# Two transformer-like blocks in fp32: transposed input, first two key blocks in turns, packed parameters

**Profile.** One profiled execution on the slowest core, in us unless ns is written; L12 is line 12 of the kernel. 1 busy time (PEld: TensorE's weight loads), 2 busy tenths in 40 slices (PEclk: granted clock), 3 DMA queues, 4 the chain that ended last, 5 costly groups with the idle time before them and its releaser, 6 DMA issues.

```text
span 2537.2 us, 41222 instructions
## 1 busy us (share of the span) xinstructions
PE 2524.5 (100%) x14843; PEld 2298.3 (91%) x14843; DVE 1807.2 (71%) x2126; ACT 1332.2 (53%) x1598; POOL 78.1 (3%) x81
## 2 busy tenths in 40 slices
PE   9999999999999999999999999999999999999998
PEld 8899999999999999998989999999999898898997
DVE  7668877667666678866797666666889666575665
ACT  6547555444444455544675555555554444454444
POOL 1000020000000002200000000000100000000000
PEclk9999999999999999999999999999999999999999
DMA  7764666666666666776456666666666666666665
GB/s 233 211 197 150 207 199 199 205 195 204 201 200 201 201 200 196 220 217 191 153 188 202 202 203 200 199 198 203 194 199 221 209 200 203 203 199 201 197 207 166
DMA packets 462940, 505.83 MB, mean 199 GB/s; under 512 B 17963, under 2 KB 415544, under 8 KB 462712
## 3 DMA queue, kind: packets, MB, share of 16 engines
q1 hardware_dynamic: 461548, 502.83, 63.7%
q10 hardware_dynamic: 1292, 1.65, 0.2%
HBM read 502.31 MB, written 3.68 MB: 199 GB/s over the span
## 4 chain that ended last, share of the span: by engine, by line
PE 99%; DVE 0%; ACT 0%; issue 0%; POOL 0%; ACTq 0%; POOLq 0%; DVEq 0%
PE acc L599 53%; PE acc L601 26%; PE acc L615 6%; PE acc L617 6%; PE acc L616 6%; PE misc L746 0%; PE misc L867 0%; PE misc L731 0%; PE misc L648 0%; PE misc L700 0%; PE misc L748 0%; PE misc L853 0%; PE misc L838 0%; PE misc L846 0%; PE misc L668 0%
## 5 line engine op out<-in xcount | busy, mean ns | idle before, releaser
L1259 DVE TENSOR_TENSOR wsp<-raw,wsp 128x1024 fp32r<-128x1024 f32 x944 | 1160.8, 1241 | 511.1 <-ACT wsp L915 478.4
L599 PE MATMUL acc<-xs,wsp 128*128 128x512 f32 x4224 | 1390.3, 383 | 1.0 <-issue 1.0
L915 ACT ACTIVATE wsp<-raw 128x1024 fp32r<-128x1024 f32 x944 | 994.7, 1059 | 673.2 <-PE acc L601 412.3
L601 PE MATMUL acc<-xs,wsp 128*128 128x256 f32 x4224 | 1151.3, 273 | 0.0
L599 PEld LDWEIGHTS acc<-xs,wsp 128*128 128x128 f32 x4224 | 798.4, 189 | 112.8 <-issue 1.6
L601 PEld LDWEIGHTS acc<-xs,wsp 128*128 128x128 f32 x4224 | 810.9, 192 | 0.6
L599 PE MATMUL acc<-hs,wsp 128*128 128x512 f32 x1536 | 504.2, 382 | 0.0
L601 PE MATMUL acc<-hs,wsp 128*128 128x256 f32 x1536 | 418.7, 273 | 0.0
L599 PEld LDWEIGHTS acc<-hs,wsp 128*128 128x128 f32 x1536 | 290.3, 189 | 40.4
L601 PEld LDWEIGHTS acc<-hs,wsp 128*128 128x128 f32 x1536 | 294.9, 192 | 0.0
L926 ACT ACTIVATE corr<-acc 128x512 f32<-128x512 f32 x203 | 121.3, 598 | 286.1 <-PE acc L601 285.8
(11 more groups left out here) (242 smaller groups left out, 1469.0 us busy)
## 6 DMA issues: line engine op xcount, KB each, us to landing
raw<-in_w_in SPq DMA_DIRECT2D x224, 512.0 KB, 4.5
raw<-in_mlp_w_up SPq DMA_DIRECT2D x128, 512.0 KB, 4.1
raw<-in_mlp_w_down SPq DMA_DIRECT2D x128, 512.0 KB, 4.6
raw<-in_w_mlp_up SPq DMA_DIRECT2D x128, 512.0 KB, 3.9
raw<-in_w_mlp_down SPq DMA_DIRECT2D x128, 512.0 KB, 4.4
raw<-in_gla_w_in SPq DMA_DIRECT2D x96, 512.0 KB, 4.3
raw<-in_gla_w_out SPq DMA_DIRECT2D x32, 512.0 KB, 4.4
raw<-in_w_out SPq DMA_DIRECT2D x32, 512.0 KB, 4.2
```

What stands on the lines that cost most here:

```text
L599: pe.matmul(bank(g, j), w_part(0, slot)[:, t, cols], taking_turns(x[:, k0 + k]), start=start, stop=False, skip_group_check=True)
L601: ins = pe.matmul(acc[:, g, j, 1], w_part(1, slot)[:, t, cols], taking_turns(x[:, k0 + k, 0]), start=False, stop=stop, skip_group_check=True)
L915: act.activation(w_part(0, slot), raw[:, slot], ACT.Copy).then_inc(hi_done, 1)
L1259: dve.tensor_tensor(w_part(1, slot), raw[:, slot], w_part(0, slot).bitcast(F32), ALU.subtract).then_inc(lo_done, 1)
```

**Timings so far.**

| | before |
|---|---|
| time, median of 3 runs | 2539.24 us (2538.81 to 2540.82) |
| profiled execution: time, span | 2539.22 us, 2537.2 us |
| TensorE matmul busy | 2524.5 us (100% of the span) |
| weight loads on TensorE | 2298.3 us (91%) |
| VectorE busy | 1807.2 us (71%) |
| ScalarE busy | 1332.2 us (53%) |
| GpSimd busy | 78.1 us (3%) |
| DMA | 505.83 MB, mean 199 GB/s |
| split of one unit, mean | ScalarE 1059 ns (L915), VectorE 1241 ns (L1259) |
| share of TensorE in the chain that ended last | 99% |

**Reference program.**

```python
def _rmsnorm(x, g):
    xf = x.astype(jnp.float32)
    y = xf * lax.rsqrt(jnp.mean(xf * xf, axis=-1, keepdims=True) + EPS)
    return (y * g.astype(jnp.float32)).astype(x.dtype)

def _gla_mixer(h, w_in, w_gate_up, b_gate, o_norm, w_out):
    proj = h @ w_in
    q, k, v, r, g_low = jnp.split(
        proj,
        [GLA_KEY_WIDTH, 2 * GLA_KEY_WIDTH, 2 * GLA_KEY_WIDTH + GLA_VAL_WIDTH,
         2 * GLA_KEY_WIDTH + 2 * GLA_VAL_WIDTH], axis=-1)
    log_a = jax.nn.log_sigmoid((g_low @ w_gate_up + b_gate).astype(jnp.float32)) / GLA_GATE_TEMP
    ...

def first_block(x, gla_norm, ...):
    h = x
    h = h + _gla_mixer(_rmsnorm(h, gla_norm[j]), ...)
    h = h + _sq_relu_mlp(_rmsnorm(h, mlp_norm[i]), mlp_w_up[i], mlp_w_down[i])
    return _rmsnorm(h, final_norm)
```

**Modification.** x is handed over a second time, transposed (`xt`), and loaded straight into the tile `xres` with features on partitions; the transposes of x and the copies of them into `xres` are gone. The token rows are still loaded, later, for the squares alone. The units of the first two key blocks are loaded and multiplied in turns, by rows of the weights: unit (0, block 0), (0, block 1), (1, block 0) and so on; the first unit is loaded and split in halves. The gate columns and the parameters are handed over in the layout of their tiles, one load each (the first gain apart), and the parameters' transposes are gone. ScalarE and VectorE get a new order of splits, squares and evacuations; GpSimd's large memsets wait until the second unit is split.

```diff
@@ -113,6 +113,14 @@
     b = np.where(n < exact, n, np.minimum(large, NBUCKET - 1))
     b = np.where(dist < 0, NBUCKET, b)
     return (np.arange(NBUCKET + 1)[:, None] == b[None, :]).astype(np.float32)
+
+
+def packed_rows(inputs):
+
+    par = np.zeros((P, 2 * P), np.float32)
+    for name, (r, k) in ROWS.items():
+        par[:, r:r + k] = inputs[name].reshape(k, P).T
+    return par
 
 
 def build(nc, a, out, scratch):
...
@@ -430,21 +439,35 @@
                 load(w, UK * P * u, col, rnd, u)
 
 
-        def parameters(names):
-            for name in names:
-                r, k = ROWS[name]
-                sp.dma_start(stage[r % P:r % P + k, r // P], a[name].rearrange("(r p) -> r p", p=P)).then_inc(par_landed, 16)
-
-        for q in range(4):
-            cols = slice(q * UK * P, (q + 1) * UK * P)
-            sp.dma_start(xtok[:, :, cols], a["x"][:, cols].rearrange("(j p) n -> p j n", p=P)).then_inc(x_landed[q], 16)
-            load(a["gla_w_in"], UK * P * q, KEYW, 0, q)
-        sp.dma_start(wg_raw[:], a["gla_w_in"][:, 2 * KEYW + 2 * VALW:].rearrange("(t p) n -> p t n", p=P)
-                     ).then_inc(wg_landed, 16)
-        others = list(ROWS)[1:]
-        for u in range(4):
-            load(a["gla_w_in"], UK * P * u, KEYW + NB, 1, u)
-            parameters(others[4 * u:4 * u + 4])
+        def features(q, k, n):
+            src = a["xt"][k * P:(k + n) * P].rearrange("(k p) t -> p k t", p=P)
+            sp.dma_start(xres[:, k:k + n], src).then_inc(x_landed[q], 16)
+
+        def first_keys(u, g):
+            load(a["gla_w_in"], UK * P * u, KEYW + g * NB, (2 * u + g) // SLOTS, (2 * u + g) % SLOTS)
+
+        def token_rows(j):
+            sp.dma_start(xtok[:, j], a["x"][j * P:(j + 1) * P]).then_inc(rows_landed[j], 16)
+
+        half = a["gla_w_in"][0:UK * P, KEYW:KEYW + NB].rearrange("(t p) n -> p t n", p=P)
+        features(0, 0, 2)
+        sp.dma_start(raw[:, 0, 0:2], half[:, 0:2]).then_inc(half_landed, 16)
+        features(1, 2, 2)
+        sp.dma_start(raw[:, 0, 2:4], half[:, 2:4]).then_inc(raw_landed[0], 16)
+        first_keys(0, 1)
+        features(2, 4, 4)
+        first_keys(1, 0)
+        first_keys(1, 1)
+        features(3, 8, 4)
+        first_keys(2, 0)
+        first_keys(2, 1)
+        features(4, 12, 4)
+        first_keys(3, 0)
+        token_rows(0)
+        first_keys(3, 1)
+        token_rows(1)
+        sp.dma_start(wg_raw[:], a["wg"].rearrange("p (t n) -> p t n", t=KT)).then_inc(wg_landed, 16)
+        sp.dma_start(par[:, KT:2 * P], a["par"][:, KT:2 * P]).then_inc(par_landed, 16)
         sp.wait_ge(wgu_clear, 1)
         for k in range(4):
             sp.dma_start(wgu_raw[32 * k:32 * k + RANK], a["gla_w_gate_up"]).then_inc(wg_landed, 16)
...
@@ -560,6 +583,7 @@
                     pool.wait_ge(ssq_done, 15)
                     pool.tensor_tensor(ssq[:], ssq[:], sq[:, :, 0], ALU.add).then_inc(ssq_done, 1)
             if norm == 0:
+                pool.wait_ge(lo_done, 2)
                 pool.memset(wgs[:].bitcast(F32), 0.0).then_inc(zero_done, 1)
                 pool.memset(wgu_raw[:], 0.0).then_inc(wgu_clear, 1)
                 own.done(pool.memset(table[:], NEG))
...
@@ -646,43 +668,39 @@
         pe.wait_ge(const_done, 2)
         for k in range(8):
             pe.matmul(flat[1][:, 0:P], ident[:], ones[:], start=True, stop=True, skip_group_check=True)
-        pe.wait_ge(gain_landed, 16)
-        pe.transpose(M[3][:, 0, 0:KT], stage[0:KT, 0], ident[0:KT, 0:KT]).then_inc(par_mm, 1)
-
-        def inputs(u):
-
-            for i in ((0, 1, 2, 3, 4, 5), (6, 7), (), ())[u]:
-                if i % 2 == 0:
-                    pe.wait_ge(x_landed[i // 2], 16)
-                if i == 3:
-                    pe.wait_ge(par_done, 1)
-                if i >= 4:
-                    pe.wait_ge(split_done, i - 3)
-                    if i % 2 == 0:
-                        pe.wait_ge(x_kept_act, i // 2 - 1)
-                    else:
-                        pe.wait_ge(x_kept, (i - 3) // 2)
-                for t in range(2):
-                    for j in range(TT):
-                        k = 2 * i + t
-                        ins = pe.transpose(M[i % 4][:, t, j * P:(j + 1) * P], xtok[:, j, k * P:(k + 1) * P], ident[:])
-                ins.then_inc(x_mm, 1)
+        def first_keys():
+
+            for u in range(4):
+                for g in range(2):
+                    n = 2 * u + g
+                    slot = n % SLOTS
+                    for t in range(UK):
+                        k = UK * u + t
+                        if t == 0:
+                            if n == 0:
+                                pe.wait_ge(lo_half, 1)
+                            else:
+                                pe.wait_ge(lo_done, n + 1)
+                        if t == 2 and n == 0:
+                            pe.wait_ge(lo_done, 1)
+                        if t % 2 == 0:
+                            pe.wait_ge(split_done, k // 2 + 1)
+                        for j in range(2):
+                            cols = slice(j * P, j * P + P)
+                            pe.matmul(bank(g, j), w_part(0, slot)[:, t, cols], taking_turns(xs[:, k]), start=(k == 0),
+                                      stop=False, skip_group_check=True)
+                            ins = pe.matmul(acc[:, g, j, 1], w_part(1, slot)[:, t, cols], taking_turns(xs[:, k, 0]),
+                                            start=False, stop=(k == KT - 1), skip_group_check=True)
+                    ins.then_inc(unit_used, 1)
 
         def first_norm():
 
             pe.wait_ge(diag_ready, 1)
-            pe.wait_ge(x_kept, 4)
-            pe.wait_ge(x_kept_act, 4)
             pe.wait_ge(const_done, 2)
             for j in range(TT):
                 ins = pe.matmul(M[0][:, 0, j * P:(j + 1) * P], ones[:], h[:, 0, j * P:(j + 1) * P], start=True, stop=True,
                                 skip_group_check=True)
             ins.then_inc(norm_mm, 1)
-
-            pe.wait_ge(par_landed, 16 * (len(ROWS) - 1))
-            pe.wait_ge(split_done, PAIRS)
-            pe.transpose(M[3][:, 0, 0:ROWS_A], stage[0:ROWS_A, 0], ident[0:ROWS_A, 0:ROWS_A])
-            pe.transpose(M[3][:, 1, 0:ROWS_B], stage[0:ROWS_B, 1], ident[0:ROWS_B, 0:ROWS_B]).then_inc(par_mm, 1)
 
         def relative_positions():
 
...
@@ -758,12 +776,16 @@
                           skip_group_check=True).then_inc(onorm_mm, 1)
 
         def straight(name, i, b, rnd, g):
-            mid = first_norm if (name, i) == ("gk", 1) else None
-            before = inputs if (name, i) == ("gk", 0) else None
+            if name == "gk" and i < 2:
+                if i:
+                    first_keys()
+                    first_norm()
+                    hooks(name, i)
+                return
             if name == "gv":
                 values(b, rnd, g, PAIR0["x1"], mid=relative_positions if i == 0 else None)
                 return
-            gemm(b, units_of(rnd, 0, 4), g, xs, split_upto(PAIR0["x1"]), mid=mid, before=before, mid_unit=3)
+            gemm(b, units_of(rnd, 0, 4), g, xs, split_upto(PAIR0["x1"]))
             hooks(name, i)
 
         straight_walk(GLA_A, straight)
...
@@ -975,37 +997,52 @@
             act.wait_ge(rstd_done, 3)
             act.activation(rtmp[:], rstd[:], ACT.Sqrt, scale=1.0 / D, bias=cst[:, 0:1]).then_inc(std_done, 1)
 
-        act.dma_start(stage[0:KT, 0], a["gla_norm"].rearrange("(r p) -> r p", p=P)).then_inc(gain_landed, 16)
+        act.dma_start(par[:, 0:KT], a["par"][:, 0:KT]).then_inc(gain_landed, 16)
         act.wait_ge(const_done, 4)
         act.activation(xsum[:, 0:1], cst[:, 0:1], ACT.Copy)
-        act.wait_ge(par_done, 1)
-        for i in range(PAIRS):
-            act.wait_ge(x_mm, i + 1)
-            for j in range(2):
-                ins = act.activation(xs[:, 2 * i + j, 0], M[i % 4][:, j], ACT.Copy, scale=prm("gla_norm", 2 * i + j))
-            ins.then_inc(hi_ready, 1)
-            if i % 2 == 0:
-                split_hi(0, i // 2)
-            else:
-                act.wait_ge(split_done, i)
-                act.activation(xres[:, 2 * i - 2:2 * i], M[(i - 1) % 4], ACT.Copy).then_inc(x_kept_act, 1)
-
-        def first_evac(g):
+        def high(q, *pairs):
+            act.wait_ge(x_landed[q], 16)
+            for i in pairs:
+                for k in (2 * i, 2 * i + 1):
+                    ins = act.activation(xs[:, k, 0], xres[:, k], ACT.Copy, scale=prm("gla_norm", k))
+                ins.then_inc(hi_ready, 1)
+
+        act.wait_ge(gain_landed, 16)
+        high(0, 0)
+        act.wait_ge(half_landed, 16)
+        act.activation(w_part(0, 0)[:, 0:2], raw[:, 0, 0:2], ACT.Copy).then_inc(hi_half, 1)
+        high(1, 1)
+        act.wait_ge(raw_landed[0], 16)
+        act.activation(w_part(0, 0)[:, 2:4], raw[:, 0, 2:4], ACT.Copy).then_inc(hi_done, 1)
+        split_hi(0, 1)
+        high(2, 2, 3)
+        split_hi(0, 2)
+        split_hi(0, 3)
+        high(3, 4, 5)
+        split_hi(1, 0)
```

(144 more changed lines are left out.)

**Effect.** The edit hardly moved the run time (+0.20%).

The changed kernel takes 2544.92 us (2543.81 to 2545.67), against 2539.20 of before in the same comparison: ratio 1.0020, 95% interval 1.0013 to 1.0026. It is 5.7 us slower. The profiled execution took 2543.84 us with a span of 2541.8, 4.6 us longer than the span of before. The value blocks, which follow the start, begin at 64.70 us in place of 60.08: the whole 4.6 us of the trace is lost ahead of them.

The account below looks back on a forecast made before the run. TensorE was taken to bound the start: key blocks end some 4 us earlier, but late norm and gate inputs put the gate product near 35.0 us, about 0.5 us later than before. Forecast 2539.5 us, range 2535.5 to 2543.5.

Parts of the forecast that it names:

- The key blocks end earlier: First two key blocks on TensorE: start near 7 us, end near 30 us instead of 33.85, some 4 us of gain.
- two small stalls: Within the key blocks on TensorE: two small stalls, allowed for in the estimated end near 30 us.
- this gain is eaten by the wait for the norm's and the gate's inputs: Before norm and gate product: inputs come last, so the product starts near 35.0 us, about 0.5 us later than before.
- the start sets the total: First 38 us: all behind is TensorE's chain, so what the start gains or loses, the total gains or loses.
- The landing: Load of the third key block's first unit: lands after 9.4 MB, near 27.4 us, at some 389 GB/s.
- The clock: TensorE before the norm: idles some 3 us; no slower clock behind it was priced.
- The prediction's slow case: Transfers at only 260 GB/s: unit lands at 38.5 us, gate product near 46, time 2551 us; slower overall given 0.11.
- The upper bound: Whole kernel: top of the predicted range 2535.5 to 2543.5 us.

**Why the prediction was wrong.**

The main cause of the slowdown: the change makes ScalarE split the first unit of the third key block before it squares the second half of the token rows, and that unit lands only at 30.1 us. Its split starts at 30.2; the matmuls of the norm start 5.3 us behind that and those of the 16 gate columns (the gate product) 7.1 us, TensorE idles 5.25 us, and its clock falls. With the two splits alone moved behind the norm and the gate columns, and every transfer left as it was, the unit still landed at 30.0 us, the gate product started at 31.73 in place of 37.34, and the kernel took 2538.91 us, where the changed one takes 2544.92 and the one of before, beside it, 2540.11.

What held:

- The key blocks end earlier. The prediction said near 30 us in place of 33.85; the trace has 30.27. The way there was partly luck: the prediction allowed for two small stalls, while in the trace the first six pairs of key matmuls took about 4 us, at half pace, in place of 2. In a run with 21 matmuls of ones put ahead of the norm the first pairs ran at full pace, TensorE then waited 1.00 us for a split, and the blocks ended at 29.85.
- That this gain is eaten by the wait for the norm's and the gate's inputs, by way of ScalarE's order. From the unit's landing to the gate product the prediction had 27.4 to 35.0, 7.6 us; the trace has 30.20 to 37.34, 7.1 us.
- That the start sets the total. In the profiled executions the value blocks begin 4.6 us later, and the span is 4.6 us longer.

What failed, two terms of the sum that led from the landing of that unit to the end:

- The landing. The prediction took the unit to be there when the 9.4 MB up to its end had passed, 0.7 MB by 5 us and 389 GB/s from there: 27.4 us. It landed at 30.1, and ScalarE began its split at 30.2, 2.8 us later than predicted. The rate held up to 25 us: the slices of the changed kernel add up to 8.6 MB, the prediction's rate to 8.5. Behind that three slices at 229 to 288 GB/s, in and just behind which the loads of the gate's columns and weights landed (25.8 to 29.1 us), put the 9.4 MB off to 28.3 us, 0.9 us late. The other 1.9 us, up to ScalarE's start, are those in which bytes of later loads passed too: by 30.0 us the slices add up to 10.0 MB, 0.6 more than stand ahead of and in the unit. That the later loads took their share from this one is argued, from that sum and from the next unit's load, which was issued 0.5 us behind and landed 1.3 us behind it. Two runs show that this landing sets the chain: with half the bytes of the token rows ScalarE started the split 2.0 us earlier and the product followed 2.0 us earlier; with the unit's load issued ahead of the gate's weights both came 0.9 us earlier. In all six traces with ScalarE's order of the change the split starts between 28.16 and 31.07 us, and the product 7.1 to 7.2 us behind it.
- The clock, which the prediction did not price at all, though it foresaw "some 3 us" of idle TensorE; the trace has 5.25. The granted clock fell from 1.00 to 0.50 while TensorE waited, and the gate product took 5.61 us in place of 3.92. With those 21 matmuls filling the gap the product started at the same time, at a granted clock of 1.00, and took 3.92 again. The Trainium skill, page "TensorE: Matmul & The Clock Gate", Part 1 on the HAM clock gate, says that the array's clock is throttled by default and that activity releases it; the trace agrees, at 0.50 behind the idle stretch and 1.00 with the stretch filled. Ten matmuls of ones, which left 3.59 us idle, did not keep it there: 0.50.

The sum by the traces: the product starts 2.92 us later (37.34 against 34.42) and runs 1.69 us longer, together 4.6 us, the difference of the spans. For these two the prediction had 0.5 us and nothing: it missed 2.3 us by the landing (2.8 us late, the chain behind it 0.5 us shorter) and 1.7 us by the clock. The medians differ by 5.7 us, 1.1 more; the profiled execution was one of the quickest of the changed kernel (2543.84, lowest 2543.81). Its mean granted clock was 0.998, as in all six runs that took 2543.81 to 2545.03; the ten with 0.997 took 2544.46 to 2545.67. So part of the 1.1 us goes with a lower clock; in which stretch isn't shown.

The prediction's slow case, transfers at 260 GB/s for the whole stretch and 2551 us, was not what happened. The upper bound, 2543.5 us, was passed by two errors of the same sign: a landing put at the passing of its bytes, and a wait priced at its length alone.

The other parts of the change don't carry the loss. The second load of the input costs by its place: 2.1 MB more lie ahead of the unit, but with the norm's work ahead of the split the same bytes cost nothing that shows (2538.91 us against 2540.11 of before). The wait of GpSimd's memsets made no difference to the time: without it 2544.98 us.

**What to carry to other kernels.**

When the front of a kernel is made faster, follow every input of the next stage to its engine queue: work that runs in order stands behind whatever load the instruction ahead of it waits for, so what the next stage needs belongs ahead of splits for the stage after it. Price a gap of some microseconds on TensorE twice, by its length and by the slower clock behind it: here 1.7 us on a 3.9 us product. And a load has not landed when the bytes up to its end could have passed: here 0.6 MB of later ones went by first, and the unit came 1.9 us behind that point.

**What the runs showed of the hardware that was not expected.**

The clock's price depends on what is under way when it is low. With the unit's load issued earlier the product began 0.9 us sooner, but ran 6.41 us in place of 5.61 and ended within 0.1 us of where it had ended. The clock was low from about 34.9 to 41.8 us there, by the shares of these two windows (0.94 and 0.74, with 0.50 between them), and from about 34.1 to 41.0 in the changed kernel. So 5.3 us of the product ran at the low level in place of 3.6. When the clock fell, TensorE had been at work again since 34.62 us:

```profile
34.50:35.00 0.50, 0.38 (x3) 0.38 (x4) 0.23 (x2) 0.50 (x2) 0.00 (x0) 0.94 0.35 119
...
41.50:42.00 0.50, 0.50 (x4) 0.36 (x3) 0.50 (x1) 0.00 (x0) 0.00 (x0) 0.74 0.03 10
```

A granted clock of 1.00 in the windows says nothing of the start of the program: the first clock record in the trace of the changed kernel stands at 10.2 us, and for the time ahead of it the windows print 1.00. The lengths tell what the level was. Ten matmuls of ones behind the key blocks took 2.40 us, 0.24 each, while eight of the same form at the start took 3.79 us, 0.47 each. The key matmuls, too, follow in pairs 0.64 us apart at first, and 0.33 apart once the record has begun:

```profile
1.68 3.79 PE L670 MATMUL misc<-ones,ident 128*128 128x128 f32 x16 [1.68 <-POOL cst L562]
...
7.08 0.63 PE L690 MATMUL acc<-xs,wsp 128*128 128x512 f32 x1
...
7.72 0.63 PE L690 MATMUL acc<-xs,wsp 128*128 128x512 f32 x1
...
10.34 0.38 PE L690 MATMUL acc<-xs,wsp 128*128 128x512 f32 x1
...
10.67 0.38 PE L690 MATMUL acc<-xs,wsp 128*128 128x512 f32 x1
```

So the start ran at the half level (1.2 of 2.4 GHz). It moved the end of the key blocks little: in three traces whose first pairs came 0.33 us apart they ended at 29.9 to 30.0 us, in the four others at 29.8 to 30.3.
